# Two-layer streaming encoder: roots without the logarithm, a shorter sample tile, tails turned earlier

**Profile.** The page is one execution under the profiler, slowest core; times in us unless marked ns, Lnnn a source line. Parts: engine busy times, 40 slices in busy tenths (PEclk is TensorE's granted clock), DMA queues, the critical chain, the costliest instruction groups (busy, mean ns, idle before and its releaser), DMA issues. The chain is left out here.

```text
span 4356.4 us, 39678 instructions
## 1 busy us (share of the span) xinstructions
PE 2449.9 (56%) x12928; PEld 1527.9 (35%) x12928; DVE 2463.5 (57%) x6129; ACT 766.7 (18%) x1962; POOL 2474.6 (57%) x2180
## 2 busy tenths in 40 slices
PE   7666881365566782845757870664656860023355
PEld 5556560243332441633534540542434430000011
DVE  3354359966655148886755158957753258844400
ACT  2232222212212113122122122012121121000000
POOL 0000015776666457866556457877666657777765
PEclk9767795686777895966877985876878985555567
DMA  3100147898888898987779898998899988999999
GB/s 138 36 4 17 68 149 251 297 376 312 296 323 330 340 406 302 367 289 281 258 260 334 315 403 297 367 368 310 298 342 361 379 344 294 371 369 369 361 370 341
DMA packets 356416, 1273.62 MB, mean 292 GB/s; under 512 B 44698, under 2 KB 51930, under 8 KB 351476
## 3 DMA queue, kind: packets, MB, share of 16 engines
q0 software_dynamic: 313344, 1140.99, 71.1%
q1 hardware_dynamic: 40564, 114.89, 7.1%
q10 hardware_dynamic: 2304, 15.21, 0.9%
HBM read 1265.84 MB, written 4.31 MB: 292 GB/s over the span
## 5 line engine op out<-in xcount | busy, mean ns | idle before, releaser
L2501 POOL DMA_INDIRECT slots<-in_peer_expert_u,table x1088 | 1326.4, 1219 | 1215.2 <-DVE table L1909 613.9
L1998 DVE SCALAR_TENSOR_TENSOR slots<-slots,xe 128x1024 f32<-128x1024 f32 x1088 | 1293.0, 1222 | 456.1 <-DMA slots<-in_peer_expert_u,table 353.2
L2501 POOL DMA_INDIRECT slots<-in_peer_expert_v,table x1088 | 1148.0, 1055 | 651.7 <-issue 297.0
L1187 PE MATMUL ps<-slots,band 128*32 128x512 f32 x4352 | 744.6, 816 | 767.0 <-DMA slots<-in_peer_expert_v,table 663.5
L1187 PEld LDWEIGHTS ps<-slots,band 128*32 128x32 f32 x4352 | 160.2, 133 | 1195.4 <-issue 1169.8
L713 PE MATMUL ps<-region_h,region_w 128*128 128x288 f32 (+1 forms) x1024 | 276.8, 429 | 103.2 <-ACTq L2123 62.2
L713 PEld LDWEIGHTS ps<-region_h,region_w 128*128 128x128 f32 x1024 | 208.0, 208 | 171.0 <-issue 112.8
L1155 PE MATMUL ps<-region_h,region_w 128*128 128x288 f32 (+1 forms) x1024 | 257.0, 405 | 6.6 <-DMA out_s_conv<-region_v 5.5
L732 PE MATMUL ps<-arena,region_h 128*128 128x256 f32 (+5 forms) x1120 | 229.4, 360 | 26.5 <-DMA arena<-in_w_in 16.1
L1155 PEld LDWEIGHTS ps<-region_h,region_w 128*128 128x128 f32 x1024 | 193.2, 194 | 87.4 <-issue 50.6
L732 PEld LDWEIGHTS ps<-arena,region_h 128*128 128x128 f32 (+1 forms) x1120 | 181.2, 183 | 82.9 <-issue 33.2
(11 more groups left out here) (378 smaller groups left out, 3476.1 us busy)
## 6 DMA issues: line engine op xcount, KB each, us to landing
region_w<-in_w_in SPq DMA_DIRECT2D x64, 512.0 KB
region_w<-in_peer_w_query SPq DMA_DIRECT2D x64, 512.0 KB
slots<-in_peer_expert_u,table POOLq DMA_INDIRECT x1088
slots<-in_peer_expert_v,table POOLq DMA_INDIRECT x1088
arena<-in_w_in ACTq DMA_DIRECT2D x12, 1024.0 KB
arena<-in_w_out SPq DMA_DIRECT2D x12, 1024.0 KB
arena<-in_w_in SPq DMA_DIRECT2D x8, 1024.0 KB
region_h<-in_w_out SPq DMA_DIRECT2D x4, 1024.0 KB
```

Of the source, the lines that this page charges most:

```text
L1187: mm = nc.tensor.matmul(ps[32 * j:32 * j + 32, 6 + half_, :], window(m % BAND, row), ring[places.slot((1, m))][:, half_ * 512:(half_ + 1) ...
L1998: V.scalar_tensor_tensor(rows, rows, 1.0, xe[:, u, :], ALU.mult, ALU.mult, accum_out=own).then_inc(x_.u_free, 1)
L2501: G.indirect_dma_start(ring[slot], None, rows, bass.IndirectOffsetOnAxis(ap=numbers, axis=0)).then_inc(loaded[slot], 16)
```

**Timings so far.**

- time, median of 3 (lowest to highest): 4344.86 us (4325.03 to 4351.65)
- profiled execution, its time; its span: 4358.2 us; 4356.4 us
- busy: TensorE, VectorE, ScalarE, GpSimd: 2449.9, 2463.5, 766.7, 2474.6 us
- moved by DMA: 1273.62 MB, mean 292 GB/s
- table gathers (L2501), u rows and v rows: 1088 of mean 1219 ns, 1088 of mean 1055 ns
- u products on VectorE (L1998): 1088 of mean 1222 ns
- GpSimd waits for VectorE's u products (L1998): 206.2 us in 46 times, longest 16.9 us
- ACT_TABLE_LOAD at L2073 and L2075 (the two roots' functions): 27 and 28, 1283 ns each
- busy share of the DMA engines, 40 equal slices of 109 us: 3100147898888898987779898998899988999999

**Computes.**

```python
h = rms_norm(x, p['norm_mix'])          # x * rsqrt(mean(x*x) + EPS) * gain
(a_qkv, a_z, a_beta, a_alpha, b_f, b_i, b_q, b_g, c_qa, c_kva, c_kpe) = split(h @ p['w_in'])
conv, new_conv = causal_conv(a_qkv, conv_buf, p['conv_w'])   # new_conv: the last 3 rows, an output
o_a, new_gdn  = gated_delta_chunked(aq, ak, av, g, beta, gdn_s0)     # chunks of 64 rows, padded with zeros
o_b, new_hgrn = hgrn2_chunked(q_b, k_b, b_i, log_f, hgrn_s0)         # chunks of 64 rows
o_a, o_b = (rms_norm(o, gain) * silu(z) for each)
o_c = chunk_causal_attention(...)                            # MLA, latents rms-normed
x = x + concat([o_a, o_b, o_c]) @ p['w_out']
# PEER: 8 heads x 16 experts of 16384 for each of the 544 rows
eidx, gate = top_k(product keys of rms_norm(x) @ w_query)
x = x + einsum(gate * gelu(einsum(h, expert_u[eidx])), expert_v[eidx])
```

**Change tried.** Inverse roots become Sqrt on ScalarE and a reciprocal on VectorE, which then waits for its own reciprocal. The sample tile gets one chunk only in both recurrences, and in GDN its norm and gate take 64 rows. TensorE transposes the tails behind column 13 of the projection into banks 2 to 4, VectorE copies them there, and TensorE waits for that copy ahead of the second half of the projection (L732). The semaphores `wcol_used` and `tm_used`, which TensorE raised after it had waited for its own products, are gone; the loads wait for the products' own semaphore or, for the second half's chunks, ScalarE's own wait for them.

```diff
@@ -49,6 +49,9 @@
 ORDER = [(2, 0, 1), (0, 1)]
 WIDTH = [2 * P + DEC, 2 * P]
 STAGES = [(l, g) for l in range(DEPTH) for g in range(2)]
+
+CHUNKS = [[(k, c) for k, t in enumerate(ORDER[g]) for c in range(1 if HALVES[g][t] == 4 else 2)] for g in range(2)]
+LAST_OF_STREAM = [0, 3]
 MT = 3
 MP = MT * P
 
...
@@ -526,7 +529,7 @@
                 sp.dma_start(params, i.params[l:l + 1, :].to_broadcast([P, 776])).then_inc(q.params_ready, 16)
             e.until(20)
             for j in range(3, 16):
-                sp.wait_ge(q.wcol_used, j - 2)
+                sp.wait_ge(q.col_bank, j - 2)
                 load_column(sp, q.wcol_ready[j % 3], i.w_in, l, j)
             sp.wait_ge(q.tail_ready, 1)
             dst, rows = ((o.s_conv, slice(3, 6)), (o.p_conv, slice(0, 3)))[g]
@@ -612,10 +615,10 @@
         def route_loads(sp, s, l):
             q = route
             for j in range(3, 16):
-                sp.wait_ge(q.wcol_used, j - 2)
+                sp.wait_ge(q.q_bank, j - 2)
                 load_column(sp, q.wcol_ready[j % 3], i.peer_w_query, l, j)
             if s + 1 < len(STAGES):
-                sp.wait_ge(q.wcol_used, 16)
+                sp.wait_ge(q.q_bank, 16)
                 first_columns(sp, STAGES[s + 1][0])
                 sp.wait_ge(q.s_bank, 16)
                 first_chunks(sp, STAGES[s + 1][0])
@@ -702,6 +705,16 @@
             pe.wait_ge(q.h_copy_v, n)
             pe.wait_ge(q.h_copy_a, n)
             pe.wait_ge(early_w, 6 * 16 * (s + 1))
+
+            def turn_tails():
+
+                pe.wait_ge(q.tails_in, NJ)
+                if g == 0:
+                    pe.wait_ge(q.wh_ready, 1)
+                for j in range(NJ):
+                    mm = nc.tensor.transpose(ps[0:6, 2 + j // 4, j % 4 * P:j % 4 * P + P], tails[:, j, :], ident)
+                mm.then_inc(q.tail_bank, 1)
+
             for j in range(16):
                 if j >= 3:
                     pe.wait_ge(q.wcol_ready[j % 3], 16 * (j // 3))
@@ -713,10 +726,9 @@
                     mm = nc.tensor.matmul(ps[:, j % 2, 0:W], w[:, c, :], hT[:, c, :], start=(c == 0), stop=(c == KC - 1))
                 mm.then_inc(q.col_bank, 1)
                 e.until(24 + 4 * j)
-                pe.wait_ge(q.col_bank, j + 1)
-                pe.sem_inc(q.wcol_used, 1)
-            if g == 0:
-                pe.wait_ge(q.wh_ready, 1)
+                if j == 13:
+                    turn_tails()
+            pe.wait_ge(q.tail_ready, 1)
             for k, (_, m, _, _) in enumerate(TM_CHUNKS + [(W_BA, 8, 0, False)]):
                 if k < len(TM_CHUNKS):
                     if k >= 2:
@@ -732,15 +744,18 @@
                         mm = nc.tensor.matmul(ps[0:R, 2 + b % 4, 0:m], hT[:, c, u * P:u * P + R], w[:, c, :], start=(c == 0), stop=(c == KC - 1))
                     mm.then_inc(q.tm_bank, 1)
                     e.until(90 + 6 * k + 2 * u)
-                pe.wait_ge(q.tm_bank, (k + 1) * n)
-                pe.sem_inc(q.tm_used, 1)
-
-            pe.wait_ge(q.col_read, 16)
-            pe.wait_ge(q.tails_in, NJ)
-            pe.wait_ge(q.tm_read, 7 * n)
-            for j in range(NJ):
-                mm = nc.tensor.transpose(ps[0:6, j // 4, j % 4 * P:j % 4 * P + P], tails[:, j, :], ident)
-            mm.then_inc(q.tail_bank, 1)
+
+        def chunks_of(g, k):
+
+            return [c for k_, c in CHUNKS[g] if k_ == k]
+
+        def out_rows(g, k):
+
+            return slice(0, C * len(chunks_of(g, k)))
+
+        def chunks_to(g, k):
+
+            return sum(k_ <= k for k_, _ in CHUNKS[g])
 
         def hgrn_tensor(pe, g, e):
             q = hgrn
@@ -780,9 +795,9 @@
                 for h in range(4):
                     nc.tensor.matmul(ps[:, 1 + k % 2, h * C:(h + 1) * C], hattn[:, u, h, :], tm[:, u, T_V + h * C:T_V + (h + 1) * C],
                                      start=(h == 0), stop=True, skip_group_check=True)
-                for c in range(2):
-
-                    pe.wait_ge(q.s_ready, 2 * k + c + 1)
+                for c in chunks_of(g, k):
+
+                    pe.wait_ge(q.s_ready, CHUNKS[g].index((k, c)) + 1)
                     for r in range(2):
                         mm = nc.tensor.matmul(ps[half(c), 1 + k % 2, r * P:(r + 1) * P], qe[:, r, u * P + c * C:u * P + c * C + C],
                                               hs[:, r, :], start=False, stop=True, skip_group_check=True)
...
@@ -944,10 +959,12 @@
                 e.until(now + 8)
                 if more:
                     turn_gram(2)
-                open_chunk(k, 1)
+                if (k, 1) in CHUNKS[g]:
+                    open_chunk(k, 1)
                 if more:
                     turn_a(2)
-                close_chunk(k, 1)
+                if (k, 1) in CHUNKS[g]:
+                    close_chunk(k, 1)
                 e.until(now + 13)
                 if more:
                     turn_kv(2)
...
@@ -1223,9 +1238,11 @@
 
         V = nc.vector
 
-        def norm_vector(v, q, g, e, gained, now):
+        def norm_vector(v, q, g, e, gained, now, done):
             n, hT = len(HALVES[g]), hT_of(g)
             v.wait_ge(q.rs_ready, 1)
+            V.reciprocal(rs[:, 0:n], rs[:, 0:n]).then_inc(q.v_done, done.up())
+            v.wait_ge(q.v_done, done.n)
             v.wait_ge(*gained)
             for u, t in enumerate(HALVES[g]):
                 V.scalar_tensor_tensor(xb[:, u, :], x[:, t, :], rs[:, u:u + 1], gain, ALU.mult, ALU.mult).then_inc(q.xb_ready, 1)
...
@@ -1279,12 +1296,13 @@
                         ins.then_inc(q.v_done, done.up())
                 ins.then_inc(q.y_ready, 1)
                 e.until(30 + 4 * j)
+            e.until(80)
+            v.wait_ge(q.tail_bank, 1)
+            V.tensor_copy(region_v[0:6, 0:QKV], ps[0:6, 2:5, :].rearrange("p b n -> p (b n)")).then_inc(q.tail_ready, 1)
             e.until(88)
             for k in range(12):
                 v.wait_ge(q.tm_read, min(7 * n, n * k // 2 + 1))
                 e.until(90 + 3 * k)
-            v.wait_ge(q.tail_bank, 1)
-            V.tensor_copy(region_v[0:6, 0:QKV], ps[0:6, 0:3, :].rearrange("p b n -> p (b n)")).then_inc(q.tail_ready, 1)
 
         def hgrn_vector(v, l, g, e):
             q, done = hgrn, Count()
@@ -1382,8 +1400,8 @@
             for k, u in enumerate(ORDER[g]):
                 v.wait_ge(q.kd_bank, k + 1)
                 V.tensor_copy(kdt[:, k % 2, :], ps[:, 0, 0:256]).then_inc(q.kd_ready, 1)
-                for c in range(2):
-                    m = 2 * k + c
+                for c in chunks_of(g, k):
+                    m = CHUNKS[g].index((k, c))
                     e.until(now + 60 + 12 * k + 6 * c)
                     v.wait_ge(q.ds_bank, m + 1)
                     V.tensor_tensor(hds.rearrange("p (r e) -> p r e", r=2), ps[:, 3 + c, 0:256].rearrange("p (r e) -> p r e", r=2),
...
@@ -1402,13 +1420,15 @@
                             V.memset(hs, 0.0).then_inc(q.s_ready, 1)
                     else:
                         ins.then_inc(q.s_ready, 1)
-                    if m + 1 < 2 * n:
+                    if m + 1 < len(CHUNKS[g]):
                         v.wait_ge(q.s_ready, m + 2)
 
                 v.wait_ge(q.osq, k + 1)
                 V.tensor_reduce(ss[:, 0:4], hosq.rearrange("p (h n) -> p h n", h=4), AX.X, ALU.add).then_inc(q.oss, 1)
                 e.until(now + 68 + 12 * k)
                 v.wait_ge(q.ors, k + 1)
+                V.reciprocal(sr[:, 0:4], sr[:, 0:4]).then_inc(q.v_done, done.up())
+                v.wait_ge(q.v_done, done.n)
                 V.tensor_tensor(hosq.rearrange("p (h n) -> p h n", h=4), ps[:, 1 + k % 2, 0:256].rearrange("p (h n) -> p h n", h=4),
                                 heads(sr[:, 0:4], C), ALU.mult).then_inc(q.o_scaled, 1)
                 v.wait_ge(q.o_scaled, k + 1)
...
@@ -1550,7 +1570,7 @@
                     hh = slice(h * P, (h + 1) * P)
                     ins = V.scalar_tensor_tensor(S[:, hh], S[:, hh], egl[:, c * gate_n + t * GH + h:c * gate_n + t * GH + h + 1],
                                                  ps[:, 5, hh], ALU.mult, ALU.add)
-                if m == (1, 3)[g]:
+                if m == LAST_OF_STREAM[g]:
                     ins.then_inc(q.v_done, done.up())
                     v.wait_ge(q.v_done, done.n)
                     V.tensor_copy(gs_out, S).then_inc(q.s_saved, 1)
@@ -1562,16 +1582,18 @@
 
             def output(k, step):
 
-                t = ORDER[g][k]
+                t, R = ORDER[g][k], out_rows(g, k)
                 if step == 0:
                     v.wait_ge(q.osq, k + 1)
-                    V.tensor_reduce(ss[:, 0:4], h3(OSQ), AX.X, ALU.add).then_inc(q.oss, 1)
+                    V.tensor_reduce(ss[R, 0:4], h3(OSQ[R, :]), AX.X, ALU.add).then_inc(q.oss, 1)
                 elif step == 1:
                     v.wait_ge(q.ors, k + 1)
-                    V.tensor_tensor(h3(OSQ), h3(ps[:, 4, :]), heads(sr[:, 0:4]), ALU.mult).then_inc(q.o_scaled, 1)
```

(66 more changed lines are left out.)

**Outcome.** Run time went down by 1.8%.

| | before | changed |
|---|---|---|
| time, median of 10 (lowest to highest), us | 4344.62 (4325.03 to 4356.65) | 4261.40 (4247.71 to 4280.02) |
| ratio, 95% interval | | 0.9818 (0.9795 to 0.9840) |
| profiled execution, its time; its span, us | 4358.2; 4356.4 | 4262.1; 4260.3 |
| first table gather released at, us | 613.9 | 574.6 |
| ACT_TABLE_LOAD in all; of them for roots, MLA's included | 117; 63 | 80; 18 |

The change makes the kernel 83 us faster by the medians. VectorE is as busy as before, TensorE lost 39 us and ScalarE 54 us of work; none of the three was the limit by its busy time. The mean granted clock of TensorE was 0.744 in both profiled executions. Of the table loads for roots 45 are gone, and 8 more are made elsewhere, so 37 fewer in all.

What follows compares the result with a forecast made beforehand. The engine-to-engine chain bounds stage one until the first gather at 613.9 us; afterwards gathers run almost unbroken. Stage one's 30 us plus 35 us later: 4345 - 65 = 4280 us, 8 in 10 between 4230 and 4332.

Steps and rivals of the forecast that it cites:

- Tails: Stage one, meeting ahead of HGRN: ScalarE's 10.0 us wait gets 7 us shorter with the store started during the projection.
- TensorE's own waits: Stage one: dropping TensorE's waits for its own columns gives some 4 us more.
- Roots: Inverse roots: 1.4 us back for each on the path, about eight of nine in stage one, 11 us.
- Chunk: Dropped second sample-tile chunk: GDN 5 us, HGRN 3 us, together 8 us in stages one and three.
- Later stages: Stages two to four: less than half of stage one's 30 us each, as gathers cover part; 35 us together.
- The other side: Moved copy and reciprocals queue behind VectorE's expert products, TensorE waits for the copy, later slots cost more: 4370 us.

**Why the prediction was right.**

It said 65 us, between 13 and 115; it was 83. The direction and the main mechanism held: a chain from engine to engine sets stage one and, through slots that come free earlier, part of the later stages. The sizes were low in two places, and in one of them, the tails, the reason given was only half the reason.

**The main cause is the projection.** With its two parts alone (the tails turned, copied and stored in the middle instead of at the end; TensorE no longer waiting for its own products) the kernel took 0.9846 of the time of before, 67 us less. Roots and the dropped chunk alone gave 0.9956, 19 us.

**Tails: 7 us were forecast for stage one, about 9 measured.** The prediction read a wait of 10.0 us at ScalarE's first operation of HGRN, laid it to the transposes, the copy, the store and its acknowledgement, and left 3 us of it for the meeting. Before the change 10.1 us lay between the last read of the projection and HGRN: 3.0 for turning, 1.75 for the copy, 1.6 until the store was acknowledged, and 3.4 in which SyncE cleared 50 semaphores, which it does ahead of every meeting and here did behind its wait for the store. With the tails in the middle SyncE had cleared them at 89.8 us, over 65 us before the meeting, and 0.4 us was left. So the 3 us for the meeting were the clears, and they went too; against this, the column with the transposes took 1.3 us longer. No run takes the clears and the store apart; the split is read from the trace. With the tails put back at the end, alone, the kernel lost 46 us. In stages one, two and four of the kernel before SyncE came last to that meeting. In stage three VectorE did, with expert products, 7.1 us after SyncE had cleared; it still did after the change, and 8.1 us from the last product to the meeting remain there.

The Trainium skill, DMA: Bandwidth & Descriptors, Anatomy of one DMA, puts a transfer's fixed cost on GpSimd's path at about 2.0 us, most of it the receipt of the write. This store of 18 KB went by SyncE's queue, and the trace has 1.6 us for it in stage one, and 4.1 us in stage four, beside the gathers.

**TensorE's own waits: "some 4 us" in stage one were forecast, 10.7 measured.** This term was mis-sized most. With the waits put back alone the kernel lost 33 us. In the first projection a column took 3.88 us without them and mostly 4.42 with them. The trace shows why: without the wait the next column's first weight load starts 0.40 us before the last product ends, with it mostly 0.27 us after (the ends of products are modelled). The Trainium skill, TensorE: Matmul & The Clock Gate, Part 2, says that weight loads are pulled ahead of products still in flight; this agrees, and a wait in between takes it away. The prediction gave no working for its 4 us. The idle time of the first half's products was 4.5 us; the busy time closed up as well (65.9 to 62.5 us), and the second half of the projection, with waits of its own, comes on top.

**Roots: 1.4 us each, eight of nine in stage one, 11 us.** Right: three HGRN roots, three GDN roots, the MLA root and the routing norm each let VectorE go 1.3 us or more earlier, together 12 us; the norm at the head of the projection gained nothing (1.88 us from the last square to the product before, 1.85 after), since one load is made on the way in both. At an HGRN root two functions had cost one load in the wait, not two: the other was made while ScalarE waited for its input. Of 37 loads saved (47 us) the end saw 23 us when logarithm and exponential were put back alone. The Trainium skill, ScalarE: Activation LUTs, What ACT_TABLE_LOAD costs, gives 1283 ns for a load, which the trace has. The Trainium skill, ScalarE: Activation LUTs, Table sets, also has Ln and Exp share one set, and the trace of before, with 55 loads for the 28 pairs outside MLA, differs.

**Chunk: 8 us in stage one.** With the second chunk put back alone HGRN got 3.5 and GDN 6.9 us longer there, 10.4 us. GDN's part is not sure: roots put back alone cost it 7.9 us, so the two make 14.8, but the whole change shortened GDN by 8.1. In stage three no gain was to be seen, and in all it is 7 us, inside the interval.

**Later stages: "less than half of stage one's gain each", 35 us together.** Stage one gave 39.3 us up to its first gather, where 30 were forecast, and 43.6 up to its last meeting. Stages two to four gave 13.3, 26.2 and 12.1 us, 52 together: less than a third of stage one's in two of them, over half in stage three. GpSimd's waits for slots fell by 67 us. The share differs by part: the projections got shorter in every stage, HGRN in stages two to four got 2 to 5 us longer.

**The other side, 4370 us, had a real mechanism of little size.** The fear was that TensorE would wait for the moved copy while VectorE is still at expert products. In stage four TensorE stood from the end of the columns at 135.6 us to 139.1 us into the stage, because VectorE's tail copy ran only at 137.3 us, behind expert products; in stage two it was 1.5 us. It never came near what the move gave.

What stays open: why the single losses add up to 108 us and the halves to 86, where the whole gave 79 by the same ratios. Each loss is sure to some 15 to 18 us and all four are counted from one measurement of the changed kernel, which was not taken beside them, so the difference may be noise; in GDN of stage one roots and chunk also may not add. What started the first projection late in two of the runs is open too.

**What to carry to other kernels.**

Look at all that one engine does ahead of a barrier, in its order, and not only at the wait that the profile names. Here a small store held up its own acknowledgement (1.6 us) and, behind it, twice as much housekeeping that waited for nothing (3.4 us of semaphore clears); making the store's input earlier took both off the path, in the three stages of four where SyncE had come last. Doing the clears ahead of the wait for the store would take off the second part alone; that wasn't tried. An engine that waits for its own result only to pass on a semaphore can lose more than its idle time shows (TensorE here: 4.5 us of idle time in a projection that got 10.7 us longer); let the reader wait for the product's own semaphore. Count a saved table load only where an engine waits for it; where loads are made while ScalarE waits for input anyway, they are free already.
